# DeltaNet: the next step's decays, exponentials, keys by keys and first masks are made inside this step

## The chip, the cores and the metric

One core of one Trainium2 chip runs the whole kernel. PE is its matrix engine, DVE, ACT and POOL work on vectors, SP issues DMAs. Each engine takes its instructions in the order in which the program lists them, and waits on semaphores. The metric is the device time of one execution in microseconds (us). Before: 2818.28 us, the median of three runs (2817.60 to 2819.17).

## The reference, cut to what matters

One block of a diffusion backbone: a token mixer and a mixture of experts. A part of the mixer is a gated DeltaNet: four heads, two directions, first over 256 context tokens (their state only), then over 1024 tokens (outputs too). Per chunk:

```
g = cumsum(g);  decay = tril(exp(g_i - g_j))
a = strict_tril((k*beta) @ k.T * decay)
t_inv = inverse(eye + a)
v_new = t_inv @ (v*beta) - (t_inv @ (k*beta*exp(g))) @ state
o     = (q*exp(g)) @ state + tril(q @ k.T * decay) @ v_new
state = state * exp(g_last) + (k * exp(g_last - g)).T @ v_new
```

## The kernel before, in words

DeltaNet works on chunks of 128 tokens: two context steps (s = 0 and 1), then eight steps with outputs (s = 2 to 9). In each step direction r = 0 works on one chunk and r = 1 on the chunk from the other end, four heads side by side, so a matrix of a direction is 128 by 4 x 128. `deltanet` runs a function `turn` on each engine, in one loop over the context steps and one over the others. What has to be done in a step:

- POOL copies the chunk's decays (`gst`), betas (`bst`), keys (`kc`), queries (`qc`) and values (`vc`) (L781 to L786). SP loads rows of decays into `eg` and of betas into `aT`, spread over all partitions.
- PE makes the sums of the decays (L2041, L2042) and keys by keys (`heads`, L2031).
- DVE makes the decay differences (L1512 to L1516), ACT their exponentials (L1075 to L1077), DVE the matrix `aT` (L1524, L1526).
- POOL cuts blocks out of `aT` by masks (L805): level 0 with `neg0`, the others with `same`. DVE adds the unit matrix to the first (L1530), the start of the inverse's transpose `tT`, and PE turns that (L2059).
- PE also turns keys and values and multiplies keys by queries (L2047, L2031, L2053); ACT makes the decayed keys (L1082), `t` and the high half of `tT` (L1085, L1086); DVE the masked attention and the values times beta (L1536, L1537), and the low half of `tT` (L1540).
- Six levels double the inverse's blocks. In each, PE makes a first product for both directions (L2073, L2075), ACT copies it as a high half (L1091, at the last level L1094), DVE takes the low half (L1547, L1550), PE makes the second products for both (L2088 to L2100), ACT copies two results (L1099, L1102; at the last level L1106) and DVE takes a low half (L1556). At level 2 PE multiplies keys by the state; DVE uses this behind levels 2 and 3 (L1563).
- Behind the levels PE multiplies the inverse by the values (L2031, sixteen passes), ACT copies the new values (L1112), PE makes output and state update (L2117, L2122, L2031), DVE adds them up (L1571, L1573).

The order on each engine is the order of the code, written by hand; an `Event` is a semaphore that counts per step, `now` waits for this step's signal and `before` for the last step's. PSUM has four banks for each direction, `bank(r, 0)` to `bank(r, 3)`, and they are used again within a step, which sets many of the waits.

All that follows DeltaNet (output projection, router, experts) waits for its last step.

Of the kernel before, what the change touches and what calls it, by code (L numbers as in the profile page):

```python
# [13 lines left out]
P = 128  # L14
# [23 lines left out]
LINKS = {False: 4, True: 6}  # L38
# [33 lines left out]
class Event:  # L72
# [9 lines left out]
    def now(self, eng, s, j):  # L82
        eng.wait_ge(self.sem, s * self.per + (self.per + j + 1))

    def before(self, eng, s, j):
        eng.wait_ge(self.sem, s * self.per + (j + 1))
# [28 lines left out]
def hybrid_block(nc, x, c, ctx_in, c_ctx, w_ada, b_ada, norm_g, w_in, conv_w, a_log, dt_bias,  # L115
# [3 lines left out]
    with es:  # L119
# [196 lines left out]
        bg = sb("bg", [P, DIRS, H])  # L316

# [43 lines left out]
        s_g = sem("decays_ready")  # L361
# [29 lines left out]
        s_ogate = sem("deltanet_done")  # L391
# [69 lines left out]
        def chunk_of(s, r, out):  # L461

            if r == 0:
                return s
            return s * -1 + (NC + NA - 1 if out else NC - 1)

        def deltanet(eng, turn):
            with eng.Fori(0, NC) as s:
                turn(s, False)
            with eng.Fori(NC, NA) as s:  # L470
                turn(s, True)

        def rows_loaded(eng, s, r, i):
            eng.wait_ge(s_w[2 * r + i], s * 16 + (16 * STAGED.count(2 * r + i) + 16))
# [77 lines left out]
        def _(sp):  # L552
# [14 lines left out]
            def load_rows(s, out):  # L567
                for r in range(DIRS):
# [4 lines left out]
                                 ).then_inc(s_w[2 * r], 16)  # L573
                    e_B.before(sp, s, 2 * NL + r)
# [13 lines left out]
            deltanet(sp, load_rows)  # L588

            sp.wait_ge(s_ogate, 1)  # L590
# [122 lines left out]
        def _(pool):  # L713
# [54 lines left out]
            pool.wait_ge(s_g, 1)  # L768
            e_st.ahead(pool)
# [3 lines left out]
            def turn(s, out):  # L773
                for r in range(DIRS):
                    d, n = dn[r], chunk_of(s, r, out)
                    e_Q.before(pool, s, r)
                    e_KV.before(pool, s, r)
                    pool.sem_inc(s_idle, 1)
                    e_qd.before(pool, s, r)
                    pool.sem_inc(s_idle, 1)  # L780
                    pool.tensor_copy(gst[:, r, :], gdec[:, bass.ds(n, 1), 4 * r:4 * r + 4].rearrange("p a h -> p (a h)"))  # L781
                    pool.tensor_copy(bst[:, r, :], beta[:, bass.ds(n, 1), 4 * r:4 * r + 4].rearrange("p a h -> p (a h)"))
# [4 lines left out]
                for l in range(LEVELS):  # L787
                    for r in range(DIRS):
                        d = dn[r]
                        if l == 0:  # L790
                            e_A.now(pool, s, r)
                            pool.sem_inc(s_idle, 1)
                        if l >= 3:
                            e_P.now(pool, s, 2 * (l - 3) + r)
                            pool.sem_inc(s_idle, 1)
                        elif l == 2:
                            e_T.now(pool, s, r)
                            pool.sem_inc(s_idle, 1)
                        else:
                            e_P.before(pool, s, 2 * (NL - 1 - l) + r)  # L800
                            pool.sem_inc(s_idle, 1)
                        mask = neg0 if l == 0 else same[:, l - 1, :]
                        dst = d["b%d" % (l % 2)]
                        m = mask[:] if l == 0 else mask
                        pool.tensor_tensor(dst, d["aT"], m.unsqueeze(1).to_broadcast([P, H, P]),  # L805
                                           ALU.mult).then_inc(e_B.sem, 1)
                        if l == 1 and out:
                            e_D.now(pool, s, r)
                            pool.sem_inc(s_idle, 1)
                            e_o.before(pool, s, r)  # L810
                            pool.sem_inc(s_idle, 1)
                            pool.tensor_tensor(d["qd"], d["qc"], d["eg"], ALU.mult).then_inc(e_qd.sem, 1)
                        elif l == 1:
                            pool.sem_inc(e_qd.sem, 1)

            deltanet(pool, turn)


            for n in range(NT):
# [1540 lines left out]
```

## Time and profile before

| | |
|---|---|
| median of 3 runs | 2818.28 us (2817.60 to 2819.17) |
| the profiled execution, its span | 2814.2 us, 2812.3 us |
| busy: PE, DVE, ACT, POOL | 2534.1, 1788.9, 1560.1, 783.3 us (90%, 64%, 55%, 28%) |
| mean granted clock of PE | 0.96 of full speed |
| DeltaNet | from 445 to 911 us of the span |

The busy shares are those of the whole span, in which the experts' blocks fill the greater part; DeltaNet has to be read from its own stretch. A timeline lists instructions in the order of their starts; in brackets stands the time for which the engine was idle before one, and what released it. Start times are those of one execution. A granted clock of 1.00 is PE's upper level (2.4 GHz), 0.50 its lower (1.2 GHz).

### The profile page before, as it was taken

What the parts mean: (1) busy time and instruction counts of PE and PEld (TensorE: products, weight loads), DVE (VectorE), ACT (ScalarE), POOL (GpSimd) and SP (SyncE); (2) the same over time, 40 slices, a digit from 0 to 9 for tenths busy, and PEclk for the clock granted to TensorE, in tenths of its full rate; (3) what the DMA queues carried; (4) which work ended last, traced back from release to release, by engine and by line L of the source; (5) the groups of instructions that cost most, each with busy time, mean ns of one, the idle gap of its engine ahead of it and who ended that gap; (6) DMA issues with size and microseconds to landing.
All of it is one profiled execution on the core that took longest, in us unless ns stands there. A gap on an engine that the chain in (4) does not pass through costs nothing. (4 is left out here: it accounts for less than half of the span.)

```text
span 2812.3 us, 136098 instructions
## 1 busy us (share of the span) xinstructions
PE 2534.1 (90%) x57273; PEld 2194.6 (78%) x57273; DVE 1788.9 (64%) x2056; ACT 1560.1 (55%) x1973; POOL 783.3 (28%) x607
## 2 busy tenths in 40 slices
PE   8999997898988885898989899999988999999993
PEld 2444556888888444898989898899888999999993
DVE  2334896656565676246181836777777877778883
ACT  3521553444444544255373745777777766677773
POOL 1201103556464012122121222222322232323321
PEclk9999998899999996899999999999999999999997
DMA  9500001000000427347191948888889878889975
GB/s 366 205 31 31 3 1 37 21 27 19 26 19 20 137 99 284 124 130 280 33 369 38 374 124 292 310 322 318 323 325 340 324 253 285 317 286 339 343 262 198
DMA packets 124478, 536.77 MB, mean 191 GB/s; under 512 B 12540, under 2 KB 13552, under 8 KB 91616
## 3 DMA queue, kind: packets, MB, share of 16 engines
q1 hardware_dynamic: 107120, 481.80, 45.7%
q0 software_dynamic: 14464, 47.79, 7.6%
q10 hardware_dynamic: 2832, 6.37, 0.6%
q8 instruction: 38, 0.62, 0.1%
q14 instruction: 24, 0.20, 0.0%
HBM read 496.99 MB, written 38.92 MB: 191 GB/s over the span
## 5 line engine op out<-in xcount | busy, mean ns | idle before, releaser
L2289 PE MATMUL ps<-qkv,weights 128*128 128x64 f16 x10496 | 939.6, 193 | 57.5 <-DVE weights L1759 26.5
L2289 PEld LDWEIGHTS ps<-qkv,weights 128*128 128x128 f16 x10496 | 922.0, 98 | 70.2 <-issue 32.9
L2290 PE MATMUL ps<-qkv,weights 128*128 128x64 f16 x10496 | 939.2, 193 | 2.9 <-issue 2.2
L2291 PE MATMUL ps<-qkv,weights 128*128 128x64 f16 x10496 | 939.3, 193 | 1.0 <-issue 0.2
L2290 PEld LDWEIGHTS ps<-qkv,weights 128*128 128x128 f16 x10496 | 922.3, 98 | 5.7 <-issue 5.7
L2291 PEld LDWEIGHTS ps<-qkv,weights 128*128 128x128 f16 x10496 | 922.4, 98 | 2.4 <-issue 2.3
L1759 DVE SCALAR_TENSOR_TENSOR weights<-hT,weights 128x2048 f16<-128x2048 f16 (+1 forms) x256 | 587.8, 2349 | 162.2 <-ACT weights L1208 132.5
L1208 ACT ACTIVATE weights<-hT 128x2048 f16 (+1 forms) x256 | 526.8, 2102 | 73.7 <-DMA hT<-in_w_gu_dram 57.7
L2306 PE MATMUL ps<-qkv,weights 128*128 128x64 f16 x5248 | 478.2, 193 | 26.7 <-DVE weights L1764 21.0
L2306 PEld LDWEIGHTS ps<-qkv,weights 128*128 128x128 f16 x5248 | 461.3, 98 | 36.5 <-DVE weights L1764 26.2
L2308 PE MATMUL ps<-qkv,weights 128*128 128x64 f16 x5248 | 477.8, 193 | 2.2 <-issue 1.8
L2307 PE MATMUL ps<-qkv,weights 128*128 128x64 f16 x5248 | 477.8, 193 | 1.6 <-issue 1.2
L2307 PEld LDWEIGHTS ps<-qkv,weights 128*128 128x128 f16 x5248 | 461.2, 98 | 3.7 <-issue 2.5
L2308 PEld LDWEIGHTS ps<-qkv,weights 128*128 128x128 f16 x5248 | 461.3, 98 | 3.6 <-issue 2.3
L864 POOL TENSOR_TENSOR qkv<-qkv 128x512 f16<-128x512 f32 x82 | 161.8, 1973 | 744.2 <-ACT qkv L1245 744.2
L1764 DVE SCALAR_TENSOR_TENSOR weights<-qkv,weights 128x2048 f16<-128x2048 f32 x128 | 300.7, 2393 | 56.8 <-ACT weights L1214 46.7
L1797 DVE TENSOR_TENSOR qkv<-ps,same 128x1024 f32<-128x1024 f32 x82 | 100.0, 1219 | 294.1 <-PE ps L2291 280.7
L1214 ACT ACTIVATE weights<-qkv 128x2048 f16<-128x2048 f32 x128 | 237.0, 1903 | 27.9 <-DMA qkv<-in_w_down_dram 19.7
L1232 ACT ACTIVATE qkv<-ps 128x1024 f16<-128x1024 f16 x83 | 84.6, 1019 | 269.0 <-PE ps L2277 269.0
L851 POOL DMA_INDIRECT qkv<-h_scratch,idx x84 | 111.6, 1328 | 431.0 <-PE ps L2277 334.7
L858 POOL DMA_INDIRECT y_scratch<-qkv,idx x82 | 163.9, 1999 | 70.2 <-ACT qkv L1257 51.7
L805 POOL TENSOR_TENSOR weights<-hT,same 128x512 f32<-128x512 f32 x120 | 160.5, 1360 | 34.1 <-PE ps L2075 34.1
(420 smaller groups left out, 4395.0 us busy)
## 6 DMA issues: line engine op xcount, KB each, us to landing
hT<-in_w_gu_dram SPq DMA_DIRECT2D x256, 1024.0 KB, 9.2
qkv<-in_w_down_dram SPq DMA_DIRECT2D x128, 1024.0 KB, 5.8
weights<-in_w_ada_dram SPq DMA_DIRECT2D x12, 2048.0 KB, 16.8
qkv<-in_w_in_dram SPq DMA_DIRECT2D x4, 2048.0 KB, 8.0
hT<-decay_rows SPq DMA_DIRECT2D x20, 256.0 KB, 3.5
hT<-beta_rows SPq DMA_DIRECT2D x20, 256.0 KB, 4.1
qkv<-in_x_dram ACTq DMA_DIRECT2D x8, 512.0 KB, 6.5
weights<-in_w_in_dram SPq DMA_DIRECT2D x2, 2048.0 KB, 14.6
```

What stands on the lines that cost most here:

```text
L858: pool.indirect_dma_start(out=y_d, out_offset=bass.IndirectOffsetOnAxis(ap=idx[:, 1:2], axis=0), in_=ysb[0:B, :], in_offset=None, bounds_c ...
L864: pool.tensor_tensor(al, act_n, ah, ALU.subtract).then_inc(s_al, 1)
L1208: act.activation(ghi[k], gstage(k, r).rearrange("p (f b) -> p b f", b=2), ACT.Copy, scale=WSCALE).then_inc(s_ghi, 1)
L1214: act.activation(dhi[j], dstage[j].rearrange("p (j n) -> p j n", j=2), ACT.Copy, scale=WSCALE).then_inc(s_dhi, 1)
L1759: dve.scalar_tensor_tensor(glo[k], gstage(k, r).rearrange("p (f b) -> p b f", b=2), WSCALE, ghi[k], ALU.mult, ALU.subtract).then_inc(s_glo, 1)
L1764: dve.scalar_tensor_tensor(dlo[j], dstage[j].rearrange("p (j n) -> p j n", j=2), WSCALE, dhi[j], ALU.mult, ALU.subtract).then_inc(s_dlo, 1)
L2289: pe.matmul(dst, ghi[k][:, b, c], xT[:, 0, k, :], start=first, stop=False, skip_group_check=True)
L2290: pe.matmul(dst, ghi[k][:, b, c], xT[:, 1, k, :], start=False, stop=False, skip_group_check=True)
L2291: last = pe.matmul(dst, glo[k][:, b, c], xT[:, 0, k, :], start=False, stop=end, skip_group_check=True)
L2306: pe.matmul(dst, dhi[j][:, i, c], ah[:, f, :], start=first, stop=False, skip_group_check=True)
L2307: pe.matmul(dst, dhi[j][:, i, c], al[:, f, :], start=False, stop=False, skip_group_check=True)
L2308: last = pe.matmul(dst, dlo[j][:, i, c], ah[:, f, :], start=False, stop=end, skip_group_check=True)
```

## The change

The work that prepares a step is taken out of the step's beginning and put into the step before, on all four engines; a function `first` does it for step 0. `step(s, out, more, next_out)` does the levels and the end of step s and, if `more`, the preparation of s + 1, for which waits get `ahead=1`.

- PE makes the sums for r = 0 behind level 3 and for r = 1 behind level 4, keys by keys in level 6 ahead of each second product (into bank 2, before: bank 1), and behind the state update it turns inverse, keys and values.
- POOL copies decays and betas behind level 2, the chunk behind level 6, and then cuts the level-0 blocks. Its decayed queries come behind both level-1 masks.
- DVE makes the decays of r = 0 behind level 4 and of r = 1 behind level 5; `aT` and the first `tT` behind level 6, ahead of output and state update; low halves and values behind these. The state update reads the last decays from a copy, `glast`.
- ACT makes the exponentials of r = 0 behind level 4, of r = 1 behind level 5.
- SP issues the `eg` loads of both directions ahead of the `aT` loads.
- The context steps and the last step are written out; the loop runs over s = 2 to 8. One semaphore (`s_ogate`) is merged into another.

The diff's core, new and unchanged lines (SP, POOL, ACT, DVE, PE in this order; the removed lines are those of `turn` above):

```diff
+ def deltanet(eng, first, step):
+     first()
+     for s in range(NC):
+         step(s, s >= NC, True, s + 1 >= NC)
+     with eng.Fori(NC, NA - 1) as s:
+         step(s, True, True, True)
+     step(NA - 1, True, False, True)
...
          sp.sem_inc(s_idle, 1)
          sp.dma_start(dn[r]["eg"], g_d[r, bass.ds(n * DIRS * H + r * H, H), :].rearrange("h q -> (h q)").partition_broadcast(P)
                       ).then_inc(s_w[2 * r], 16)
+     for r in range(DIRS):
+         n = chunk_of(s, r, out)
          e_B.before(sp, s, 2 * NL + r)
          sp.sem_inc(s_idle, 1)
          sp.dma_start(dn[r]["aT"], b_d[bass.ds(n * DIRS * H + r * H, H), :].rearrange("h q -> (h q)")
...
+ def stage_decays(s, out, ahead):
      for r in range(DIRS):
+         n = chunk_of(s, r, out, ahead)
+         e_G.before(pool, s, r, ahead)
+         e_KV.before(pool, s, r, ahead)
          pool.sem_inc(s_idle, 1)
          pool.tensor_copy(gst[:, r, :], gdec[:, bass.ds(n, 1), 4 * r:4 * r + 4].rearrange("p a h -> p (a h)"))
+         pool.tensor_copy(bst[:, r, :], beta[:, bass.ds(n, 1), 4 * r:4 * r + 4].rearrange("p a h -> p (a h)")
+                          ).then_inc(e_g.sem, 1)
+ def stage_chunk(s, out, ahead):
+     for r in range(DIRS):
+         d, n = dn[r], chunk_of(s, r, out, ahead)
+         e_Q.before(pool, s, r, ahead)
+         e_ws.before(pool, s, r, ahead)
+         pool.sem_inc(s_idle, 1)
+         e_qd.before(pool, s, r, ahead)
+         pool.sem_inc(s_idle, 1)
          pool.tensor_copy(d["kc"], qkvT[:, H:2 * H, bass.ds(n * P, P)])
          if out:
              pool.tensor_copy(d["qc"], qkvT[:, 0:H, bass.ds(n * P, P)])
          pool.tensor_copy(d["vc"], qkvT[:, 2 * H:3 * H, bass.ds(n * P, P)]).then_inc(e_st.sem, 1)
+ def first_blocks(s, ahead):
+     for r in range(DIRS):
+         e_A.now(pool, s, r, ahead)
+         e_P.before(pool, s, 2 * (NL - 1) + r, ahead)
+         pool.sem_inc(s_idle, 1)
+         masked(r, 0)
+ def step(s, out, more, next_out):
+     for l in range(1, LEVELS):
 ...
+         if l == 2 and more:
+             stage_decays(s, next_out, 1)
+     if more:
+         stage_chunk(s, next_out, 1)
+         first_blocks(s, 1)
...
+ def exponentials(s, r, out, ahead):
+     d = dn[r]
+     e_E.now(act, s, r, ahead)
+     if out:
+         act.activation(d["eg"], d["eg"], ACT.Exp)
+     act.activation(ge[:, r, :], gs[:, r, :], ACT.Exp)
+     act.activation(d["decay"], d["decay"], ACT.Exp).then_inc(e_D.sem, 1)
+ def inverses_and_keys(s, ahead):
      for r in range(DIRS):
+         e_X.now(act, s, r, ahead)
+         act.activation(dn[r]["t"], bank(r, 2), ACT.Copy).then_inc(e_Xc.sem, 1)
      for r in range(DIRS):
+         act.activation(tTh[r][:, 0], dn[r]["tT"], ACT.Copy, scale=TSCALE).then_inc(e_Th.sem, 1)
+     for r in range(DIRS):
+         e_Q.now(act, s, r, ahead)
          for h in range(H):
+             last = act.activation(dn[r]["kdec"][:, h, :], bank(r, 0)[:, h, :], ACT.Copy,
+                                   scale=ge[:, r, 8 + h:9 + h])
          last.then_inc(e_KA.sem, 1)
...
+         if more and 4 <= l < 4 + DIRS:
+             exponentials(s, l - 4, next_out, 1)
      for r in range(DIRS):
          d = dn[r]
          e_u.now(act, s, r)
          e_o.before(act, s, r)
          act.activation(d["vnew"], bank(r, 0), ACT.Copy).then_inc(e_vn.sem, 1)
+     if more:
+         inverses_and_keys(s, 1)
...
+ def decays(s, r, ahead):
+     d = dn[r]
+     e_G.now(dve, s, r, ahead)
+     small = bank(r, 3)[:, 0, :]
+     e_D.before(dve, s, r, ahead)
+     rows_loaded(dve, s, r, 0, ahead)
+     link(dve.tensor_copy(gs[:, r, 0:8], small[:, 0:8]))
+     dve.tensor_tensor(gs[:, r, 8:12], gs[:, r, 4:8], gs[:, r, 0:4], ALU.subtract)
+     for h in range(H):
+         last = dve.scalar_tensor_tensor(d["decay"][:, h, :], d["eg"][:, h, :], gs[:, r, h:h + 1],
+                                         zmask[:, r, :], ALU.subtract, ALU.min)
+     last.then_inc(e_E.sem, 1)
+ def matrix(s, ahead):
      for r in range(DIRS):
          d = dn[r]
+         e_D.now(dve, s, r, ahead)
+         rows_loaded(dve, s, r, 1, ahead)
+         link(dve.tensor_tensor(d["aT"], d["aT"], d["decay"], ALU.mult))
+         e_K.now(dve, s, r, ahead)
+         dve.tensor_tensor(d["aT"], d["aT"], bank(r, 2), ALU.mult).then_inc(e_A.sem, 1)
      for r in range(DIRS):
          d = dn[r]
+         e_B.now(dve, s, r, ahead)
+         e_u.before(dve, s, r, ahead)
+         dve.tensor_tensor(d["tT"], d["b0"], ident[:].unsqueeze(1).to_broadcast([P, H, P]),
+                           ALU.add).then_inc(e_T.sem, 1)
+ def values(s, out, ahead):
+     for r in range(DIRS):
+         e_Th.now(dve, s, r, ahead)
+         dve.scalar_tensor_tensor(tTh[r][:, 1], dn[r]["tT"], TSCALE, tTh[r][:, 0], ALU.mult,
+                                  ALU.subtract).then_inc(e_Tl.sem, 1)
      for r in range(DIRS):
          d = dn[r]
+         e_Q.now(dve, s, r, ahead)
+         dve.scalar_tensor_tensor(bg[:, r, :], bst[:, r, :], -1.0, ge[:, r, 0:4], ALU.mult, ALU.mult)
+         dve.tensor_copy(glast[:, r, :], ge[:, r, 4:8])
          if out:
              dve.tensor_tensor(d["attnT"], bank(r, 3), d["decay"], ALU.mult)
          dve.tensor_tensor(d["vb"], bank(r, 1), spread(bst[:, r, :]), ALU.mult).then_inc(e_KV.sem, 1)
...
+         if more and 4 <= l < 4 + DIRS:
+             decays(s, l - 4, 1)
+     if more:
+         matrix(s, 1)
...
          for h in range(H):
+             last = dve.scalar_tensor_tensor(d["state"][:, h, :], d["state"][:, h, :], glast[:, r, h:h + 1],
                                              bank(r, 3)[:, h, :], ALU.mult, ALU.add)
          last.then_inc(e_S.sem, 1)
+     if more:
+         values(s, next_out, 1)
...
+ def sums(s, r, ahead):
+     e_g.now(pe, s, r, ahead)
+     e_R.before(pe, s, r, ahead)
+     small = bank(r, 3)[:, 0, :]
+     pe.matmul(small[:, 0:4], tri[:, r, :], gst[:, r, :], start=True, stop=True)
+     pe.matmul(small[:, 4:8], ones[:], gst[:, r, :], start=True, stop=True).then_inc(e_G.sem, 1)
+ def keys_by_keys(s, r, ahead):
+     kc = dn[r]["kc"]
+     e_st.now(pe, s, r, ahead)
+     heads(bank(r, 2), lambda h: kc[:, h, :], lambda h: kc[:, h, :]).then_inc(e_K.sem, 1)
+ def turns(s, out, ahead):
      for r in range(DIRS):
          d = dn[r]
+         e_T.now(pe, s, r, ahead)
          for h in range(H):
+             last = pe.transpose(bank(r, 2)[:, h, :], d["tT"][:, h, :], ident[:])
+         last.then_inc(e_X.sem, 1)
+     for r in range(DIRS):
+         for h in range(H):
+             pe.transpose(bank(r, 0)[:, h, :], dn[r]["kc"][:, h, :], ident[:])
+     for r in range(DIRS):
+         d = dn[r]
+         e_S.before(pe, s, r, ahead)
+         e_E.now(pe, s, r, ahead)
          if out:
              heads(bank(r, 3), lambda h: d["kc"][:, h, :], lambda h: d["qc"][:, h, :])
          for h in range(H):
              last = pe.transpose(bank(r, 1)[:, h, :], d["vc"][:, h, :], ident[:])
          last.then_inc(e_Q.sem, 1)
...
          for r in range(DIRS):
+             if whole and more:
+                 keys_by_keys(s, r, 1)
...
+             if l == 1:
+                 e_KV.now(pe, s, r)
...
+         if more and 3 <= l < 3 + DIRS:
+             sums(s, l - 3, 1)
...
+         if more:
+             e_E.now(pe, s, r, 1)
          heads(bank(r, 3), lambda h: d["kdec"][:, h, :], lambda h: d["vnew"][:, h, :]).then_inc(e_o.sem, 1)
+     if more:
+         turns(s, next_out, 1)
```

## Rows read from the trace of the kernel before

**Rows 1.** Busy time by stretch, from first mask to first mask (columns: us, busy us (instructions) per engine, PEclk, DMA share, GB/s).
```profile
463.94:506.04 42.10, 37.09 (x470) 35.26 (x470) 27.32 (x63) 20.93 (x53) 22.08 (x22) 0.89 0.10 27
506.04:547.03 40.99, 37.49 (x479) 35.44 (x478) 27.32 (x63) 20.79 (x54) 23.18 (x24) 0.88 0.11 26
...
592.58:868.74 276.16, 246.09 (x3099) 235.39 (x3098) 173.19 (x397) 124.79 (x324) 154.06 (x156) 0.93 0.08 23
```

**Rows 2.** ACT timeline, levels of step 3 and on (start us, us, line, operation, idle before, releaser).
```profile
603.22 0.41 ACT L1099 ACTIVATE weights<-ps 128x256 f32<-128x256 f32 x1 [0.68 <-PE ps L2096]
...
604.50 0.40 ACT L1099 ACTIVATE weights<-ps 128x256 f32<-128x256 f32 x1 [0.62 <-PE ps L2096]
...
611.76 0.38 ACT L1091 ACTIVATE weights<-ps 128x256 f16<-128x256 f32 x1 [2.28 <-PE ps L2075]
...
616.86 0.38 ACT L1099 ACTIVATE weights<-ps 128x256 f32<-128x256 f32 x1 [0.46 <-PE ps L2096]
...
617.56 0.38 ACT L1099 ACTIVATE weights<-ps 128x256 f32<-128x256 f32 x1
...
618.63 0.38 ACT L1091 ACTIVATE weights<-ps 128x256 f16<-128x256 f32 x1 [0.41 <-PE ps L2075]
...
622.08 0.60 ACT L1094 ACTIVATE weights<-ps 128x512 f16<-128x512 f32 x1 [0.56 <-PE ps L2075]
...
635.71 0.63 ACT L1075 ACTIVATE hT<-hT 128x512 f32<-128x512 f32 x1 [8.20 <-DVE hT L1516]
...
636.35 0.61 ACT L1077 ACTIVATE hT<-hT 128x512 f32<-128x512 f32 x1
...
652.25 0.38 ACT L1091 ACTIVATE weights<-ps 128x256 f16<-128x256 f32 x1 [0.41 <-PE ps L2075]
...
657.46 0.38 ACT L1091 ACTIVATE weights<-ps 128x256 f16<-128x256 f32 x1 [2.28 <-PE ps L2075]
```

**Rows 3.** DVE timeline of the same step.
```profile
618.25 0.42 DVE L1556 SCALAR_TENSOR_TENSOR weights<-ps,weights 128x256 f16<-128x256 f32 x1 [0.28 <-ACT weights L1102]
...
634.19 0.16 DVE L1512 COPY gs<-ps 128x8 f32<-128x8 f32 x1
...
634.47 1.13 DVE L1516 SCALAR_TENSOR_TENSOR hT<-hT,gs,zmask 128x128 f32<-128x128 f32 x4
...
637.07 0.68 DVE L1524 TENSOR_TENSOR hT<-hT 128x512 f32<-128x512 f32 x1
...
640.32 3.41 DVE L1530 TENSOR_TENSOR weights<-weights,ident 128x512 f32<-128x512 f32 x2 [0.45 <-POOL weights L805]
643.65 0.68 DVE L1536 TENSOR_TENSOR hT<-ps,hT 128x512 f32<-128x512 f32 x1
...
646.05 2.35 DVE L1540 SCALAR_TENSOR_TENSOR weights<-weights 128x512 f16<-128x512 f32 x2
```

**Rows 4.** PE timeline of the same step, behind the levels.
```profile
624.80 2.07 PE L2031 MATMUL ps<-hT,weights 128*128 128x128 f32 x16
...
632.07 0.28 PE L2041 MATMUL ps<-gst,tri 128*128 128x4 f32 x2
...
635.77 0.60 PE L2047 MATMUL ps<-ident,hT 128*128 128x128 f32 x4
```

**Rows 5.** POOL timeline of the same step.
```profile
615.21 2.50 POOL L805 TENSOR_TENSOR weights<-hT,same 128x512 f32<-128x512 f32 x2 [0.80 <-PE ps L2075]
...
617.90 0.61 POOL L783 COPY hT<-qkv 128x512 f32 x1
...
638.83 2.68 POOL L805 TENSOR_TENSOR weights<-hT,neg 128x512 f32<-128x512 f32 x2 [17.32 <-DVE hT L1526]
```

**Rows 6.** Stretches of 2 us around the clock's fall (columns as in Rows 1).
```profile
594.00:596.00 2.00, 0.84 (x8) 0.60 (x7) 1.93 (x2) 0.12 (x1) 2.00 (x3) 1.00 0.00 0
...
600.00:602.00 2.00, 2.00 (x13) 2.00 (x13) 2.00 (x2) 0.38 (x1) 2.00 (x2) 0.50 0.35 120
...
606.00:608.00 2.00, 2.00 (x35) 2.00 (x35) 0.49 (x2) 0.77 (x2) 2.00 (x2) 0.89 0.00 0
```

More of the change, by code:

```diff
@@ L37 @@
 TSCALE = 1024.0
-LINKS = {False: 4, True: 6}
+LINKS = 6
 LEVELS = 7
@@ L80, in ahead, with now, before @@
         eng.sem_inc(self.sem, self.per)
[L82 to L86, printed above, removed]
+    def now(self, eng, s, j, ahead=0):
+        eng.wait_ge(self.sem, s * self.per + ((1 + ahead) * self.per + j + 1))
+    def before(self, eng, s, j, ahead=0):
+        eng.wait_ge(self.sem, s * self.per + (ahead * self.per + j + 1))
 class Chain:
@@ L807, in turn @@
[L807 to L816, printed above, removed]
+                        pool.sem_inc(s_idle, 1)
@@ L1537, in turn, with first, step @@
                     dve.tensor_tensor(d["vb"], bank(r, 1), spread(bst[:, r, :]), ALU.mult).then_inc(e_KV.sem, 1)
+            def first():
                 for r in range(DIRS):
-                    e_Th.now(dve, s, r)
-                    dve.scalar_tensor_tensor(tTh[r][:, 1], dn[r]["tT"], TSCALE, tTh[r][:, 0], ALU.mult,
-                                             ALU.subtract).then_inc(e_Tl.sem, 1)
+                    decays(0, r, 0)
+                matrix(0, 0)
+                values(0, False, 0)
+            def step(s, out, more, next_out):
+                o_at = [o_acc[:, bass.ds(chunk_of(s, r, out) - NC, 1), :].rearrange("p a (h q) -> p (a h) q", h=H)
+                        if out else None for r in range(DIRS)]
+                looped = not isinstance(s, int)
+                if looped:
+                    link.turn(s - NC, LINKS)
                 for l in range(1, LEVELS):
@@ L1572, in turn @@
                     for h in range(H):
-                        last = dve.scalar_tensor_tensor(d["state"][:, h, :], d["state"][:, h, :], ge[:, r, 4 + h:5 + h],
+                        last = dve.scalar_tensor_tensor(d["state"][:, h, :], d["state"][:, h, :], glast[:, r, h:h + 1],
                                                         bank(r, 3)[:, h, :], ALU.mult, ALU.add)
                     last.then_inc(e_S.sem, 1)
-                link.end(NA - NC if out else NC)
-            deltanet(dve, turn)
+                if more:
+                    values(s, next_out, 1)
+                if looped:
+                    link.end(NA - 1 - NC)
+            deltanet(dve, first, step)
             dve.wait_ge(e_S.sem, 2 * NA + 2)
-            dve.sem_inc(s_ogate, 1)
+            dve.sem_inc(s_g, 1)
             def gate_o(n):
@@ L2054, in turn, with first, step @@
                     last.then_inc(e_Q.sem, 1)
+            def first():
                 for r in range(DIRS):
-                    d = dn[r]
-                    e_T.now(pe, s, r)
-                    for h in range(H):
-                        last = pe.transpose(bank(r, 2)[:, h, :], d["tT"][:, h, :], ident[:])
-                    last.then_inc(e_X.sem, 1)
+                    sums(0, r, 0)
+                for r in range(DIRS):
+                    keys_by_keys(0, r, 0)
+                turns(0, False, 0)
+            def step(s, out, more, next_out):
                 for l in range(1, LEVELS):
```

140 lines of the change are left out of this document (45 added, 95 removed).

## Prediction

> **What bounds the kernel now.** I read first the stretches by step: six steps of DeltaNet take 276.16 us, 46.03 each, the two before the outputs 42.10 and 40.99 [rows 1]. Nothing else runs meanwhile and all that follows waits for the last step, so a microsecond per step is a microsecond of the kernel. Then I followed one step through the timeline of each engine, from the ACT copy of level 3 at 611.76 to the same copy one step on at 657.46: 45.70 us [rows 2]. It has two halves. Levels 3 to 6 and the products behind them run until PE is free at 632.07 [rows 4]; there PE hardly waits, and ACT and DVE pass halves to it. From 632.07 to the copy of level 2 at 652.25 [rows 2, 4] lie 20.2 us in which the next step is prepared in a chain: sums on PE, decays on DVE at 634.19, exponentials on ACT at 635.71, the product into aT at 637.07, POOL's masks at 638.83, DVE's additions at 640.32, its values at 643.65 and low halves at 646.05 [rows 2, 3, 5]. The clock comes on top: PE was busy 0.84 of 2 us at 594, and soon after it was granted 0.50, from 600 to after 606 [rows 6]. So levels 1 and 2 run at half clock.
>
> **The change on the path.** I keep the times of this step and write where each event falls after the change, with the clock at full speed and no engine in another's way at first.
>
> Sums (0.36 us) now stand behind levels 3 and 4 on PE. At level 4 PE waits for DVE anyway (ACT's copy at 616.86 waited 0.46 [rows 2]), and later for ACT: nothing. Without that cover they cost 0.7 us.
>
> Behind level 4 DVE ends its low half: the operation of 618.25 lets go at 618.61. Then come the decays: from their copy to the exponentials they took 634.19 to 635.71, 1.52 us [rows 2, 3], so ACT starts its exponentials at 620.13. These take 635.71 to 636.96, 1.25 [rows 2]; the next copy follows at 621.41. ACT's queue is in order, and behind this wait stand its copies of level 5, which came at 618.63. That is +2.78, a wait which before is not there. Since both first products are then long ready, the rest of level 5 shrinks by 0.32. The same stall follows level 5: the copy of level 6 comes at 627.20 instead of 622.08 [rows 2], +5.12.
>
> Keys by keys add two blocks of 0.9 us on PE (half of the sixteen passes that took 2.07 at 624.80, back to back [rows 4]) in level 6. The first lies in PE's wait for ACT, the second stands before the last product: +0.45 net. The products behind the levels begin at 630.37 instead of 624.80 [rows 4].
>
> They take 7.27 us until PE is free (624.80 to 632.07 [rows 4]): 637.64. DVE builds aT from 629.1 in 2.8 us, POOL masks from 630.85 (2.68 for both [rows 5]), DVE adds until 635.7 (3.41 [rows 3]). All this lies beside those products; behind the additions in DVE's queue stand the state updates, which end at 639.84 as PE's last product sets. Here is the gain: decays, exponentials, aT, masks and additions are gone from behind the step.
>
> What is left behind it: PE turns four matrices at 0.44 each (635.77 to its next at 636.21 [rows 4]), then twice queries (0.9) and values (0.44): 642.07. ACT's decayed keys end at 643.5. DVE's low halves of the first inverse meet POOL's masks of level 2 and end at 643.2; the values cost two operations of 0.60 (four from 643.65 to 646.05 [rows 3]) and two tiny ones per direction, 1.4, the new copy of the last decays (0.1) among them: 646.0, and the low half of level 1 at 646.42. PE's second half of level 1 follows, and level 2's copy at 648.56. Level 2 to 3 takes 5.21 at full clock (652.25 to 657.46 [rows 2]): 653.77. **42.0 us instead of 45.7.**
>
> **Two terms against it.** First, POOL now copies keys, queries and values for the next step right behind its level-6 masks. Those start at 615.21, here 615.57, and take 2.50; six copies spaced 0.55 (one takes 0.61) then run from 618.0 to 621.3 [rows 5], and the first decays start at 618.61, in their midst. Two DVE operations on 512 elements with only SBUF operands show what POOL does: 0.68 alone at 637.07, 1.7 each at 640.32 beside masks [rows 3, 5]; those reading PSUM stay at 0.68 (643.65). The additions alternate with the masks, one whole operation each. The decays are one subtraction and four operations of 0.28 [rows 3], all from SBUF. No row has them beside copies: at the lower end this costs 0; at the upper, each waits for one copy: the first for the rest of one (0.3), the other four for 0.55 each, +2.5. I take 2.5, as the additions are the nearest kind. The second decays find POOL idle.
>
> The Trainium skill, page "SBUF — State Buffer", section "SBUF: two separate sides", says that VectorE operations with two SBUF inputs and GpSimd operations that read SBUF share one port pair as an exclusive lock for the whole instruction. The additions beside the masks agree; for copies no row here shows it. By the rule the sum has the 2.5; without it, the first rival holds.
>
> Second, the clock. With the 2.5 PE has nothing from 619.6, when its first products of level 5 are done (a microsecond after the first of them was copied, at 618.63), until ACT's copy has ended at 624.3: 4.7 us without a product. The clock fell after less (594 to 600, where busy time is 0.84 in 2 us [rows 6]); I expect 0.50 from about 622 to 630. ACT's two copies of a level, which follow PE's two products, lie 0.70 apart at full clock (616.86, 617.56) and 1.28 apart at half (603.22, 604.50) [rows 2]. So level 5 loses two times 0.58, 1.1; level 6 mostly hides in ACT's second stall, 0 to 0.6. I take 1.35. Level 1, which lost this way before, is now at full clock.
>
> So 42.0 + 2.5 + 1.35 = **45.9 us per step**. Seven such turns against 46.03 [rows 1]: -0.9 us.
>
> **Beside the loop.** From step 0 to 1 two exponentials (0.54 each) and two copies (1.1 of the 2.5) fall away, and behind the step two products of 0.60 on DVE and some 2.4 of PE's: 39.9. From 1 to 2 the next step is a full one, but this one has no products for outputs beside which the additions could lie, so that only 2.5 of the 45.9 go: 43.4. Together 83.3 against 83.1 [rows 1], +0.2. The first preparation has lost an overlap: keys were turned and decayed during the exponentials, now four turnings at half clock (0.88 each, 3.5) stand behind the inverse, beside DVE's low halves: between 0 and 3.5, I take 2.2. Row loads go out in another order, and those of the second direction no longer stand behind the first's beta rows: nothing, they land long before. POOL's staging of the decays waits for the values, and behind it stand the masks of level 3, ready at 649 and wanted at 652.6: nothing; late by more, they would hold PE. The unrolled steps are more code to fetch: nothing, or at the far end the longest wait in the level chain (2.28 [rows 2]) at each of three new stretches, 7 us.
>
> Sum: -0.9 + 0.2 + 2.2 = +1.5 us on the profiled execution's own 2814.2 (span 2812.3). It lies 4.1 under the median of the runs, 2818.3, so I predict **2820 us**: no change. A measurement here tells about 0.2% (5.6 us) from nothing. My times of events are good to about 1.2 us a step, which gives this case its own range, 2808 to 2830.
>
> **Rivals.**
> A. Copies don't hold DVE up. Then ACT's stall at level 4 is 2.8 us, PE's gap 2.1 us, and the clock falls in between none and all of the steps; I take half (0.75 on average): 42.75 per step, -23 in seven turns; about -4 in the two turns before; +2.2: -25, **2794**. For it: no row shows a copy beside such an operation. Against it: the additions at 640.32. Chance 0.25.
> B. Copies do, but the clock stays up: 44.55 per step, -10 in the loop and -2 before it, +2: **2808**. The 4.7 us gap speaks against it. Chance 0.05.
> C. Slower: the lower clock lasts into the products behind level 6. These are the 7.27 us in which PE never waits, so half clock there costs up to its own length; two more microseconds per step over nine, +18, on top of my sum: **2838**. It decides from the point where the granted clock is still 0.50 when PE starts those products (630.4 in my times, 634 with both terms). For it: a second gap of 1.45 us in level 6. Against it: PE otherwise works through from 624, and in this step it came back after 6 to 8 us of steady work [rows 6]. Chance 0.20.
> My forecast has the remaining 0.50.
>
> **Chances.** Faster: all of A, most of B and 0.23 of my forecast's 0.50, 0.41. Slower: most of C and 0.2 of the 0.50, 0.27. Within 0.2%: 0.32. The range reaches into A as far as 2790 and takes in C: 2790 to 2838.
>
> **What would show it.** The profile after should have ACT idle about 4 us before the exponentials behind level 4, released by the decays' DVE line, and about 2 behind level 5; decays of the first direction taking over 3 us from first to last with POOL's copies between them and the second's 1.4; masks and additions during PE's products; the 8 us waits of ACT for the decays and the 17 us waits of POOL gone; PE's clock full in levels 1 and 2 and 0.50 in level 5. If the first decays take 1.4 us too, A is right. If the steps last under 44 us, a term against it is too big; if level 1 still runs at 0.50, the gain was overrated and it gets slower.

## The result, and the profile after

| | before | after |
|---|---|---|
| median | 2818.24 us (2816.31 to 2821.10, 6 runs) | 2803.76 us (2798.81 to 2809.48, 6 runs) |
| the profiled execution, its span | 2814.2, 2812.3 us | 2802.93, 2801.2 us |
| DeltaNet, first memset to last state update | 465.0 us | 445.3 us |
| from there to the end of the span | 1901.8 us | 1908.6 us |

The ratio is 0.9949 [0.9935, 0.9963]: 0.5% faster. I had forecast no change at 2820. The wide range, 2790 to 2838, holds the time, but only by its stretch towards rival A; the range of the forecast itself, 2808 to 2830, does not. In the two profiles DeltaNet lost 19.7 us where I expected 1.5 more, it started 1.7 later, and what follows took 6.8 us more, which I had not expected.

Stretches of the kernel after, each step from DVE's first use of the keys-by-state product (L1624) to the next one's (columns as in [rows 1]): steps 0 and 1, six steps, and all that follows DeltaNet.

```profile
482.01:519.23 37.22, 32.48 (x470) 31.03 (x469) 27.12 (x65) 19.31 (x52) 21.86 (x22) 1.00 0.11 30
519.23:561.73 42.50, 36.36 (x486) 34.87 (x485) 29.13 (x68) 20.57 (x54) 26.15 (x26) 0.92 0.08 27
...
605.54:868.44 262.90, 235.01 (x3098) 228.69 (x3097) 185.24 (x410) 122.64 (x324) 153.10 (x152) 0.95 0.07 22
...
892.63:2801.20 1908.57, 1707.27 (x50038) 1607.34 (x50038) 1255.50 (x1007) 1176.48 (x1169) 481.91 (x282) 0.97 0.71 252
```

Six steps take 43.82 us each, against 46.03 [rows 1] and the forecast 45.9. ACT's timeline of one of them, level 3 to level 3 (607.38 to 651.16), answers to [rows 2].

```profile
607.38 0.38 ACT L1133 ACTIVATE weights<-ps 128x256 f16<-128x256 f32 x1 [2.28 <-PE ps L2156]
...
617.45 0.63 ACT L1106 ACTIVATE hT<-hT 128x512 f32<-128x512 f32 x1 [3.44 <-DVE hT L1558]
...
618.61 0.64 ACT L1133 ACTIVATE weights<-ps 128x256 f16<-128x256 f32 x2
620.29 0.38 ACT L1141 ACTIVATE weights<-ps 128x256 f32<-128x256 f32 x1 [1.05 <-PE ps L2179]
...
621.57 0.38 ACT L1141 ACTIVATE weights<-ps 128x256 f32<-128x256 f32 x1 [0.62 <-PE ps L2179]
...
624.05 0.63 ACT L1106 ACTIVATE hT<-hT 128x512 f32<-128x512 f32 x1 [1.81 <-DVE hT L1558]
...
625.20 1.06 ACT L1136 ACTIVATE weights<-ps 128x512 f16<-128x512 f32 x2
...
645.96 0.38 ACT L1133 ACTIVATE weights<-ps 128x256 f16<-128x256 f32 x1 [0.40 <-PE ps L2156]
...
651.16 0.38 ACT L1133 ACTIVATE weights<-ps 128x256 f16<-128x256 f32 x1 [2.28 <-PE ps L2156]
```

The picture is the forecast one: ACT waits 3.44 us for the first decays and 1.81 for the second, the copies of level 5 stand behind the exponentials, and the copies of one level lie 1.28 apart (620.29, 621.57), the distance of the lower clock. The sizes differ; and POOL's wait ahead of the level-0 blocks is shorter (11.40 us for 17.32) but not gone. DVE's and POOL's timelines of the same step show the collision of decays and copies, and PE's the gap ahead of level 5 and the start of the products behind the levels:

```profile
614.58 0.32 DVE L1555 TENSOR_TENSOR gs<-gs 128x4 f32<-128x4 f32 x1
614.81 2.61 DVE L1558 SCALAR_TENSOR_TENSOR hT<-hT,gs,zmask 128x128 f32<-128x128 f32 x4
...
622.88 1.13 DVE L1558 SCALAR_TENSOR_TENSOR hT<-hT,gs,zmask 128x128 f32<-128x128 f32 x4
...
630.19 3.43 DVE L1574 TENSOR_TENSOR weights<-weights,ident 128x512 f32<-128x512 f32 x2 [0.44 <-POOL weights L807]
...
637.95 2.82 DVE L1580 SCALAR_TENSOR_TENSOR weights<-weights 128x512 f16<-128x512 f32 x2
640.69 0.15 DVE L1585 SCALAR_TENSOR_TENSOR bg<-bst,ge 128x4 f32<-128x4 f32 x1
```

```profile
613.71 0.61 POOL L800 COPY hT<-qkv 128x512 f32 x1
614.26 0.61 POOL L802 COPY hT<-qkv 128x512 f32 x1
...
615.38 0.67 POOL L800 COPY hT<-qkv 128x512 f32 x1
615.99 0.67 POOL L802 COPY hT<-qkv 128x512 f32 x1
...
628.68 2.71 POOL L807 TENSOR_TENSOR weights<-hT,neg 128x512 f32<-128x512 f32 x2 [11.40 <-DVE hT L1569]
```

```profile
619.02 0.22 PE L2169 MATMUL ps<-weights 128*128 128x64 f16 x1 [3.25 <-ACT weights L1133]
...
628.41 2.07 PE L2099 MATMUL ps<-hT,weights 128*128 128x128 f32 x16
```

The four decays take 2.61 us beside copies and 1.13 alone; the subtraction 0.32 and 0.16. The copies are spaced 0.55 before the decays and 0.61 among them. The clock, in stretches of 2 us of the same step: PE has nothing at all from 616 to 618, and from 620 to 622 it is busy throughout at 0.50, its lower level.

```profile
616.00:618.00 2.00, 0.00 (x0) 0.00 (x0) 1.42 (x3) 0.55 (x2) 1.28 (x3) 1.00 0.15 56
618.00:620.00 2.00, 0.97 (x19) 0.98 (x20) 0.76 (x2) 1.24 (x5) 0.00 (x0) 0.77 0.00 0
620.00:622.00 2.00, 2.00 (x35) 1.91 (x33) 0.42 (x1) 1.08 (x4) 0.00 (x0) 0.50 0.00 0
622.00:624.00 2.00, 2.00 (x17) 1.96 (x15) 1.70 (x7) 0.23 (x1) 0.00 (x0) 0.88 0.00 0
```

### The profile page after: what moved, and what is told of

Read it like the earlier page. It is cut to its first block and busy times, and to the rows that moved or that the text cites. A ratio compares the mean times of both kernels' runs of the same rounds, so it can differ in the third digit from the quotient of the medians.

```text
span 2801.2 us, 135939 instructions
## 1 busy us (share of the span) xinstructions
PE 2514.6 (90%) x57273; PEld 2179.1 (78%) x57273; DVE 1802.1 (64%) x2076; ACT 1556.8 (56%) x1972; POOL 795.3 (28%) x607
## 3 DMA queue, kind: packets, MB, share of 16 engines
q1 hardware_dynamic: 107120, 481.80, 45.7%
## 5 line engine op out<-in xcount | busy, mean ns | idle before, releaser
L2395 PE MATMUL ps<-qkv,weights 128*128 128x64 f16 x5248 | 477.5, 193 | 26.7 <-DVE weights L1832 22.3
L884 POOL DMA_INDIRECT qkv<-h_scratch,idx x84 | 124.5, 1482 | 435.2 <-PE ps L2366 339.0
L807 POOL TENSOR_TENSOR weights<-hT,same 128x512 f32<-128x512 f32 x120 | 162.6, 1380 | 39.9 <-PE ps L2156 39.6
```

The source lines that it names most:

```text
L807: pool.tensor_tensor(dn[r]["b%d" % (l % 2)], dn[r]["aT"], mask.unsqueeze(1).to_broadcast([P, H, P]), ALU.mult).then_inc(e_B.sem, 1)
L2395: pe.matmul(dst, dhi[j][:, i, c], ah[:, f, :], start=first, stop=False, skip_group_check=True)
```

## The experiments

All diffs are against the kernel after, unless something else is said. A step is the distance between the same operations (L1624 in the kernel after) of two steps, as above.

**POOL's copies behind the first decays.**

```
                 if more:
+                    e_E.now(pool, s, 0, 1)
+                    pool.sem_inc(s_idle, 1)
                     stage_chunk(s, next_out, 1)
```

> POOL copies the next step's keys, queries and values only once the first direction's decays are made; all else as in the changed kernel. Theory (copies and decays shut each other out, one whole operation each): the four decay operations of the first direction take 1.13 us again instead of 2.61, the time from their copy to the exponentials falls from 3.07 to 1.5 us, a turn of the loop from 43.8 to about 42.3, DeltaNet from 445.3 to about 432. Rival (the decays behind level 4 are slow for another reason, as their place beside PE's sums or the row loads): they stay at 2.6, a turn at 43.8. Second rival: the copies now come too late for keys by keys in level 6 and a turn does not get shorter than 43.5 though the decays do.

Measured: 2780.92 us (2777.73 to 2786.24), ratio 0.9885 [0.9868, 0.9902]. Two steps of this kernel, one in which the clock stays up and one in which it falls for a while:

```profile
684.61:725.70 41.09, 37.44 (x518) 36.37 (x517) 29.13 (x70) 20.49 (x54) 25.50 (x26) 1.00 0.08 26
601.35:643.51 42.16, 38.79 (x518) 37.66 (x517) 29.12 (x69) 20.48 (x54) 25.49 (x26) 0.96 0.07 25
```

The first of them on ACT's timeline:

```profile
686.45 0.39 ACT L1135 ACTIVATE weights<-ps 128x256 f16<-128x256 f32 x1 [2.28 <-PE ps L2158]
...
694.89 0.63 ACT L1108 ACTIVATE hT<-hT 128x512 f32<-128x512 f32 x1 [1.81 <-DVE hT L1560]
...
696.05 0.64 ACT L1135 ACTIVATE weights<-ps 128x256 f16<-128x256 f32 x2
...
701.58 1.06 ACT L1138 ACTIVATE weights<-ps 128x512 f16<-128x512 f32 x2
```

The decays take 1.13 us again, ACT waits 1.81 instead of 3.44 for them, and from the copy of level 3 to that of level 5 it is 9.60 us instead of 11.23 (607.38 to 618.61): the collision costs 1.63 us a step. From there to the copy of level 6 it is 5.53 instead of 6.59: the clock costs 1.06. Behind level 6 both kernels have the same times (25.97 and 25.96 us to the next copy of level 3). So 41.1 + 1.6 + 1.1 = 43.8, the step of the kernel after (of its last six one takes 43.30 and the last 44.38). The step is shorter than the 42.3 that I expected of this kernel, because from 643 on the clock no longer falls either.

**Exponentials one level later on ACT.**

```
+                    if more and 5 <= l < 5 + DIRS:
+                        exponentials(s, l - 5, next_out, 1)
                     for r in range(DIRS):
 ...
-                    if more and 4 <= l < 4 + DIRS:
-                        exponentials(s, l - 4, next_out, 1)
```

> ACT's exponentials stand one level later, behind its copies of the first products of levels 5 and 6, instead of ahead of them; all else as in the changed kernel. Theory (ACT's queue, in which the copies of level 5 and 6 stand behind a wait for DVE's decays, is what the levels lose): the copy of level 5 comes about 3.5 us behind that of level 4 instead of 7.5; the wait moves behind the copies, where 1 to 2 us of it are left at level 5 and less at level 6; a turn of the loop takes 40 to 41 us instead of 43.8. Rival (the clock that falls in level 5, or DVE itself, sets the time of levels 5 and 6): a turn stays above 43.

Measured: 2773.19 us (2770.19 to 2773.66), ratio 0.9853 [0.9837, 0.9870]; 41.1 us a step, just over the 40 to 41 expected. ACT no longer holds up the copies of level 5. But the decays still take 2.61 us, and now DVE's low halves of level 5, behind them in its queue, are late: PE waits 1.57 us for them, 10.43 us behind ACT's copy of level 3 (the two lines that follow), and the clock falls.

```profile
637.18 0.38 ACT L1133 ACTIVATE weights<-ps 128x256 f16<-128x256 f32 x1 [2.28 <-PE ps L2156]
```

```profile
647.61 0.30 PE L2179 MATMUL ps<-weights 128*128 128x64 f16 x4 [1.57 <-DVE weights L1608]
```

```profile
644.30:647.70 3.40, 1.83 (x31) 1.71 (x31) 3.37 (x8) 1.22 (x3) 2.77 (x5) 1.00 0.32 110
647.70:651.20 3.50, 3.50 (x41) 3.41 (x41) 1.85 (x8) 2.00 (x7) 0.00 (x0) 0.51 0.00 0
```

**Decays and exponentials behind the levels.** On DVE, and in the same way on ACT ahead of each copy of the new values:

```
-                    if more and 4 <= l < 4 + DIRS:
-                        decays(s, l - 4, 1)
                 if more:
+                    for r in range(DIRS):
+                        decays(s, r, 1)
                     matrix(s, 1)
```

> DVE's decays and ACT's exponentials of the next step stand behind level 6 instead of behind levels 4 and 5 (exponentials of a direction ahead of its copy of the new values); sums, keys by keys, masks and all the rest as in the changed kernel. Theory: both stalls of ACT in the levels go (3.8 and 2.3 us), the granted clock stays at 1.00 in levels 4 to 6, keys by keys are then worth 1.3 us on PE, and some 2 us come back behind the levels, where the additions and the state updates of DVE now end later than PE's last product: a turn of about 39 us (38.5 to 40.5). Rival (making the decays during the levels is what the change gains by, since the chain behind the step is what counts): a turn of 44 us or more.

Measured: 2792.96 us (2781.33 to 2799.53), ratio 0.9919 [0.9889, 0.9949]. That is not the 39 us expected. Two of the seven steps from s = 2 on, in which the clock stays up, take 41.2 us; of the others, in which it falls, most take 44.3:

```profile
689.49:730.66 41.17, 37.69 (x518) 36.49 (x517) 29.96 (x68) 20.46 (x54) 26.12 (x26) 1.00 0.08 25
730.66:775.01 44.35, 40.85 (x518) 39.66 (x517) 30.01 (x70) 20.46 (x54) 26.19 (x26) 0.92 0.08 24
```

Where the clock stays up, decays behind the levels are no dearer than between them with the copies out of the way (41.17 and 41.09). In the second step the clock falls at its end, where levels 1 and 2 lie, as in the kernel before:

```profile
768.00:770.00 2.00, 2.00 (x12) 2.00 (x11) 0.72 (x2) 0.46 (x2) 1.64 (x2) 0.50 0.00 0
...
772.00:774.00 2.00, 2.00 (x34) 2.00 (x31) 0.42 (x1) 1.22 (x4) 0.51 (x1) 0.50 0.00 0
```

There a fall costs 3.2 us (44.35 - 41.17), three times one in level 5. It also lasts longer: the clock is at 0.50 from before 768 to after 774, against some 3.4 us (618 to 624) in the step of the kernel after that is shown above. But length alone doesn't make the price: in the following step of the kernel after the clock was low for as long as here (mean 0.92, too), and the step took 43.80 us, the one shown above 43.79.

```profile
692.62:736.42 43.80, 39.65 (x518) 38.59 (x517) 30.78 (x70) 20.46 (x54) 25.60 (x26) 0.92 0.09 24
```

**The kernel before again.**

> The kernel before once more, for a second profile. In the first pair of profiles DeltaNet is 19.7 us shorter after the change, yet the stages behind it take 6.9 us more (1908.6 against 1901.7 from the end of DeltaNet to the end), nearly all in the experts' blocks. If that is scatter from run to run, this profile has those stages several us away from 1901.7; if it belongs to the change, it has them within 2 us of it.

Measured: 2815.3 us; DeltaNet 464.9 us, what follows 1903.8. So DeltaNet repeats within 0.1 us, the part after it within 2.0, which lies between the two cases of the forecast and decides for neither.

**Both moves together**, copies behind the decays and exponentials one level later.

> On the changed kernel, both of: GpSimd's copies of the chunk wait for the first direction's decays, and the exponentials stand one level later on ACT. In the kernel with the later exponentials alone the level-5 products waited 1.57 us for low halves that stood behind four decays of 2.61 us, the clock fell behind that wait, and a step took 41.1 us. Theory (collision and clock are two prices in series): without the copies the four decays take 1.13 us, the wait and the fall go, and a step takes 38.5 to 40; DeltaNet ends 8 to 18 us earlier, at 2755 to 2765 us. Rival (the copies only move on to other small DVE operations, the low halves of level 5 or 6): a step stays at 41 us and the time at 2773.

Measured: 2759.52 us (2757.30 to 2762.10), ratio 0.9797 [0.9780, 0.9813]; 38.46 us a step, 39.02 the last. Its last six steps together, and all that PE waited for in one of them (total us, times, longest):

```profile
594.29:825.62 231.33, 223.24 (x3098) 218.65 (x3097) 177.21 (x409) 122.25 (x324) 152.42 (x152) 1.00 0.09 25
```

```profile
PE ps L2181 <- DVE weights L1610: 0.6, 1, 0.6
PE ps L2156 <- ACT weights L1145: 0.4, 1, 0.4
PE ps L2156 <- ACT hT L1121: 0.2, 1, 0.2
```

In these steps the clock stays up, and PE waits 1.2 us in 38.46. Without the collision the exponentials' old place alone costs 41.10 - 38.46 = 2.6 us a step.

**The gap filled**, on the kernel with the later exponentials. The products only keep PE busy; nobody reads them.

```
+                        if l == 5 and r == 0 and more:
+                            e_R.before(pe, s, 1, 1)
+                            pe.sem_inc(s_idle, 1)
+                            for _ in range(8):
+                                pe.matmul(bank(1, 3)[:, 1:4, :], ident16, ident16.unsqueeze(1).to_broadcast([P, 3, P]),
+                                          start=True, stop=True)
                         e_Pl.now(pe, s, 2 * (l - 1) + r)
...
-                    if more and 3 <= l < 3 + DIRS:
-                        sums(s, l - 3, 1)
+                    if more and l in (3, 5):
+                        sums(s, (l - 3) // 2, 1)
```

> The changed kernel with the exponentials one level later; besides, TensorE issues eight products of 384 columns, whose result nobody reads, into a free bank in the 1.57 us for which it waits in level 5, and the sums of the second direction stand behind level 5. Nothing waits less for data. If the clock's fall behind that wait has a price on the path, the fall goes and a step takes 39.8 to 40.3 us instead of 41.1, some 2764 us in all. If ACT and DVE set the pace in levels 5 and 6, a step stays at 41.1 us (2773) although the clock stays up.

Measured: 2768.09 us (2764.90 to 2771.35), ratio 0.9829 [0.9813, 0.9846]; 39.97 us a step. (The sums of the second direction stand behind level 5, to leave the bank free.) PE still needs the same low halves, but with the products it is busy 2.69 of 3.40 us in that place (the first row) and the clock stays up in all steps (the second).

```profile
644.30:647.70 3.40, 2.69 (x53) 1.91 (x53) 2.90 (x6) 1.51 (x4) 2.09 (x4) 1.00 0.25 72
594.70:794.50 199.80, 191.92 (x2622) 185.13 (x2621) 153.88 (x341) 102.30 (x270) 127.97 (x130) 1.00 0.09 26
```

The moved sums don't explain the shorter step: PE gets the low halves 10.43 us behind ACT's copy of level 3, as without the edit.

```profile
636.50 0.38 ACT L1133 ACTIVATE weights<-ps 128x256 f16<-128x256 f32 x1 [2.28 <-PE ps L2156]
```

```profile
646.93 0.29 PE L2185 MATMUL ps<-weights 128*128 128x64 f16 x4 [0.71 <-DVE weights L1608]
```

So the clock has a price of its own, 1.0 to 1.2 us a step (40.99 to 41.14 against 39.97), as the two kinds of step of the first experiment had shown (42.16 against 41.09; a third, at 0.96 as well, took 41.82).

**The experts' loop moved in the code.** Two kernels: the one with the later exponentials, with 418 instructions that are never executed ahead of PE's loop over the experts' blocks; and the kernel before with 1630, by which that loop stands further on in the kernel after. The edit of the first:

```
+            with pe.If(nprev > MAXB - 3):
+                for _ in range(418):
+                    pe.sem_inc(s_idle, 1)
```

> The changed kernel with the exponentials one level later, and 418 instructions ahead of the experts' loop of TensorE that are never executed. Theory (the 5 us more after DeltaNet come from where the loop's code stands): DeltaNet as before at 421 us, and the gaps of 0.1 to 0.3 us at the loop's head, one in each of some 80 turns, fall under 0.1 us or change by another amount; the part after DeltaNet goes from 1905 to about 1900. Rival (they come from what the memory and the DMAs do): gaps and the part after DeltaNet stay at 1905 us.

> The kernel before, with 1630 instructions ahead of the experts' loop of TensorE that are never executed, so that the loop stands where the changed kernel has it. By the theory of code position the gaps at the loop's head grow from under 0.1 us to 0.1 to 0.3 us in some 75 turns, and the part after DeltaNet from 1902 to 1904 us to about 1908; by its rival both stay. DeltaNet itself stays at 465 us.

Measured: 2777.83 us (2777.23 to 2779.55), ratio 0.9861 [0.9844, 0.9877], and 2818.53 us (2811.59 to 2825.45), ratio 0.9999 [0.9988, 1.0010]. PE's products in that loop come in threes. The rows are those of the first of three, over 1610 us without the loop's first turns, in the kernel with the later exponentials and in the one with 418 instructions more. Behind the second bar stands PE's idle time ahead of these products, and what ended it ("issue": the profile shows nothing that PE waited for):

```profile
L2378 PE MATMUL ps<-qkv,weights 128*128 128x64 f16 x10316 | 919.2, 193 | 57.8 <-issue 26.7 <-DVE weights L1827 24.9 <-DVE qkv L1865 3.6
```

```profile
L2381 PE MATMUL ps<-qkv,weights 128*128 128x64 f16 x10268 | 914.8, 193 | 55.1 <-DVE weights L1827 28.6 <-issue 18.4 <-DVEq L1845 4.1
```

The idle time that nothing explains falls from 26.7 to 18.4 us. In the kernel before it is 17.5, with the 1630 instructions 18.8: they did not bring it to that of the kernel after, 26.9. The jump itself cost some 5 us, from DeltaNet's end to the experts' first product (198.6 against 193.7, 199.0 against 194.1), so that the part after DeltaNet, 1907.8 and 1901.5 us, says little.

**Two more instructions ahead of that loop**, carried out once, on the kernel with both moves and on the kernel after:

```
+            for _ in range(2):
+                pe.sem_inc(s_idle, 1)
             pe.wait_ge(s_meta, 1)
```

> The kernel with both moves (copies behind the decays, exponentials one level later; 2759.5 us), and two instructions more on TensorE, carried out once, between DeltaNet and the experts' loop, so that the loop's code stands two instructions further on. With the same loop, padding that is jumped over took the gaps at the loop's head from -37 to -48.7 us in all (negative: products overlap), but cost as much at the jump. Theory (the place of the code alone sets the gap): the gaps go by 11 us without a jump, and the part after DeltaNet falls by 3 to 5 us to some 1903, the time to 2755 to 2757. Rival (two instructions leave the loop's place as it is, or the gaps are filled by later waits): part and time stay at 1907 and 2759.

> The changed kernel with the same two instructions alone. Theory: DeltaNet stays at 445 us; the gaps at the loop's head go by 11 us; the part after DeltaNet comes back from 1908 to about 1903 us, the time from 2804 to about 2800. Rival: nothing changes.

Measured: 2756.45 us (2750.09 to 2760.91), ratio 0.9790 [0.9774, 0.9807], and 2799.65 us (2796.01 to 2800.12), ratio 0.9947 [0.9931, 0.9962]. The rows as above, in the kernel after and in the kernel after with the two instructions:

```profile
L2378 PE MATMUL ps<-qkv,weights 128*128 128x64 f16 x10283 | 916.4, 193 | 59.4 <-issue 26.9 <-DVE weights L1827 26.2 <-DVEq L1845 2.5
```

```profile
L2380 PE MATMUL ps<-qkv,weights 128*128 128x64 f16 x10313 | 918.1, 193 | 60.0 <-issue 29.7 <-DVE weights L1827 23.0 <-DVEq L1845 4.1
```

The gaps don't go: what nothing explains is 26.9 us without and 29.7 with the two instructions, and 29.1 and 30.5 in the kernel with both moves. (The -37 and -48.7 us in the first of these expectations are no rows of a trace; the rows here take their place.) The part after DeltaNet falls from 1906.8 to 1904.4 and from 1908.6 to 1906.2. These 2.4 us are about what two profiles of one kernel differ by, and the next kernel, with the same two instructions, took 1906.8. In the ratio of the kernel after (0.9949 and 0.9947) nothing shows either. So two instructions are not shown to do anything.

**Masks of level 2 behind the low halves**, on the kernel with both moves and the two instructions:

```
                         elif l == 2:
-                            e_T.now(pool, s, r)
+                            e_Tl.now(pool, s, 1)
```

> The kernel with both moves and the two instructions; besides, GpSimd makes the masks of level 2 only when DVE has made the low halves of the first inverse, beside which they now stand (2.82 us for two that would take 1.4). Theory (TensorE sets the pace of this step: it waits 1.2 us in 38.46): DVE gains 1.4 us there, but of it only the 0.6 us for which TensorE waits on level 1's low halves can come out: a step takes 37.9 to 38.4, the time falls by 0 to 5 us. Rival (DVE's chain through the low halves sets the pace): a step falls by 1 to 1.4 us, the time by 9 to 12 us.

Measured: 2749.01 us (2744.86 to 2750.26), ratio 0.9772 [0.9757, 0.9787]; 37.70 us a step. DVE's low halves, with the masks starting behind them:

```profile
613.07 1.29 DVE L1582 SCALAR_TENSOR_TENSOR weights<-weights 128x512 f16<-128x512 f32 x2
```

```profile
614.54 2.51 POOL L807 TENSOR_TENSOR weights<-hT,same 128x512 f32<-128x512 f32 x2 [2.11 <-DVE weights L1582]
```

They take 1.29 instead of 2.82 us, and a step 0.76 less: nearer to the 0.6 of PE's wait than to the 1.4 of DVE's gain, though a little over what I expected. PE's waits in a step are down to 0.6 us. DeltaNet takes 391.7 us instead of 404.0; 5.5 of that lie in the one step from s = 1 to s = 2, in which the clock had fallen (41.57 us at 0.88) and now stays up (36.06). It is the fastest version here: 2.3% under the kernel before, 1.8% under the kernel after by their ratios.

## Why the prediction was wrong

The mechanism was right and its sizes were off. It balanced gains of 3.7 us a step against two terms of 3.85, and three errors of one sign, two of 0.9 us and one of 0.3, tipped the balance. The prediction's own words were that a step under 44 us means a term against it is too big. The measured 43.8 lies between the steps of rivals A (42.75) and B (44.55), whose mechanisms are both wrong.

| per step | forecast | measured | from |
|---|---|---|---|
| all but the two terms | 42.0 | 41.1 | steps of the first experiment with the clock up |
| copies among the first decays | 2.5 | 1.6 | copy of level 3 to level 5: 11.23 against 9.60 |
| clock | 1.35 | 1.1 | copy of level 5 to level 6: 6.59 against 5.53 |
| sum | 45.9 | 43.8 | |

**The step that failed first: "I take 2.5, as the additions are the nearest kind."** I gave each decay the full spacing of a copy on top of its own time, 0.55 + 0.28. In the trace the pair of them takes 0.61 to 0.69, little more than the copy: the five operations lost 1.6 us, not 2.5. The subtraction lost 0.16 instead of 0.3. The nearest kind had said so: a mask takes 1.25 alone (2.50 for two [rows 5]) and an addition 0.68, but the pair ran at 1.7 us, not at 1.9 [rows 3]. The Trainium skill, page "SBUF — State Buffer", section "SBUF: two separate sides", has an exclusive lock for the whole instruction, by which the pair would take both times in full. The trace agrees that these two hold each other up, but not in the size, and the measurement decides. It was a bound that I took as the value, although the prediction had 0 to 2.5. Rival A, that copies don't hold DVE up, fell all the same: they do, 2.61 us for 1.13.

**"42.0 us instead of 45.7" was 0.9 too long.** Up to the copy of level 6 I had 15.44 us from that of level 3, and the first experiment's step has 15.13 (686.45 to 701.58). That is so although the sums, which I put at nothing, cost 0.17: in the kernel after DVE's last low half of level 4 stands 6.66 us behind the copy of level 3 (614.04 to 607.38), before 6.49 [rows 2, 3]. The products then take their 7.27 as forecast (628.41 to 635.68). The other 0.6 lies behind them: I had DVE's low halves end 12.83 us after these products begin, and they ended at 640.69, 12.28 after 628.41 (the prediction shows no working for its figure); the values behind them took 1.34 us for each direction instead of 1.4. The copy of level 2 stands 17.55 us behind the products' start (645.96), against 18.19.

**The clock was nearly right.** It falls in level 5, the copies lie 1.28 apart, and it costs 1.06 of 1.35. It is low for some 3.4 us where I expected 8 (622 to 630). PE's gap was 3.25 us instead of 4.7: 0.9 of the difference is what the copies didn't take. Rival B (it stays up) was wrong for this kernel, and so was C: from 622 to 624 the clock is back at 0.88, before the products behind level 6 begin (628.41). The filled gap showed that the fall has a price and isn't merely the sign of a wait.

**Beside the loop** I was too high as well. Seven turns gave -15.5 us (7 x 2.21) for -0.9. From step 0 to 2 it took 79.7 (37.22 + 42.50) for 83.3, about as much less as the three errors make in two turns (2 x 2.1); the 39.9 in this sum adds up to 40.1 by its own terms. The first preparation gave -0.4 (34.68 against 35.10 from the first memset to the first step's L1624) for +2.2: the lost overlap of keys and exponentials did not come out. I have made no experiment on that.

**The part after DeltaNet is a term I did not have.** By the medians the kernel gained 14.5 us of DeltaNet's 19.7, so the rest took about 5 us more (the ratio is good to some 4 us). In the profiles the part after DeltaNet took 1905 to 1909 us in the kernel after and in the four experiments that leave PE's experts' loop in its place, in the kernel before 1902 and 1904. Where the loop stands in the code changes PE's idle time at its head by some 9 us (26.9 against 17.5), but that this is what the time rose by is not shown: two profiles of one kernel differ by 2 us, and kernels with the same loop in the same place by more. The cause stays open.

Together, on the profiled execution: DeltaNet 21.2 us under the forecast, its start 1.7 and the part behind it 6.8 over, and so 2802.9 us in place of 2815.7.

## What to carry to other kernels

A collision of two engines has to be sized by the spacing at which the pair runs, not by adding two durations: where a row has only another pair, as here additions beside masks, take its bound as an end of the range. When work is put into the gaps of an in-order queue, look at what stands behind the first wait: the change gained 0.5%, and the same change with one wait ahead of POOL's copies and the exponentials one level later gains 2.0%. When a sum is small because two big terms cancel, the range of each is the forecast.

## What the runs showed of the hardware that I had not expected

- The price of a lower clock is not one figure: a fall cost 0.7 to 1.2 us in levels 5 and 6, where about twice the time at 0.50 made one step no longer, and 3.2 us in levels 1 and 2. Eight products that nobody reads bought 1.1 us a step back.
- 418 instructions that are jumped over, ahead of the experts' loop, took PE's unexplained idle time in it from 26.7 to 18.4 us, while two that are carried out changed nothing (26.9 and 29.7); a jump over 418 instructions and one over 1630 cost some 5 us each.
